# Partial rotary embedding of the dilated heads: a half-turn on TensorE instead of a VectorE shuffle

### What is the reference?

```python
def partial_rope(x, positions):
    inv_freq = ROPE_THETA_2 ** (-jnp.arange(0, ROT_DIM, 2, dtype=jnp.float32) / ROT_DIM)   # ROT_DIM = 32
    ang = positions.astype(jnp.float32)[..., None] * inv_freq
    cos = jnp.cos(ang)[:, :, None, :]
    sin = jnp.sin(ang)[:, :, None, :]
    xr = x[..., :ROT_DIM].astype(jnp.float32)
    x1, x2 = xr[..., :ROT_DIM // 2], xr[..., ROT_DIM // 2:]
    rot = jnp.concatenate([x1 * cos - x2 * sin, x2 * cos + x1 * sin], axis=-1)
    return jnp.concatenate([rot.astype(x.dtype), x[..., ROT_DIM:]], axis=-1)
```

### What was edited?

The turn is a product with a constant 32x32 matrix of 0, 1 and -1, queued on TensorE behind a unit of weights; VectorE multiplies its result, read from PSUM, by the sine. The shuffle and the one negation of a half of the sine go away, and GpSimd's in-place multiply waits for the product instead of the shuffle.

```diff
+    half = np.zeros((32, 32), np.float32)
+    for i in range(16):
+        half[i + 16, i] = -1.0
+        half[i, i + 16] = 1.0
...
-    dil = []
+    dil = [("half", half)]
...
-        def pe_none(n):
-            for _ in range(n):
+        def pe_half(e, x, hf, br):
+            buf = (dq if x == "q" else dk)[hf % 2]
+            o = claim(e, SIDE, "half", x, hf, br)
+            e.wait_ge(*at("out", "lin", ("d" + x, hf), br))
+            mm(e, o[0:32, 0:512], dc["half"][0:32, :], buf[0:32, 2 * br:2 * br + 2, :].rearrange("p a b -> p (a b)"),
+               True, True).then_inc(*up("pe_dil", ("ps", "half", x, hf, br)))
+
+        def pe_halves(e, x, hf):
+            e.wait_ge(*at("const dil"))
+            for br in range(3):
+                pe_half(e, x, hf, br)
                 yield
...
-                pe_linear(e, ("dk", hf), of_H, None, itertools.chain(pe_none(3), pairs), [1, 1, 1, 1, 1, 0, 0, 1])
+                halves = pe_halves(e, "q", hf)
+                pe_linear(e, ("dk", hf), of_H, None, itertools.chain(halves, pairs), [1, 1, 1, 1, 1, 0, 0, 1])
+                run_on(halves, 99)
+                halves = pe_halves(e, "k", hf)
                 pe_linear(e, ("dv", hf), lambda kt, i, w, y: (H[y][:, kt, (i % 2) * 128:(i % 2 + 1) * 128],
                                                               w[:, (i // 2) * 256:(i // 2 + 1) * 256]),
-                          None, itertools.chain(pe_none(3), pairs), [1, 1, 1, 1, 1, 0, 0, 0])
+                          None, itertools.chain(halves, pairs), [1, 1, 1, 1, 1, 0, 0, 0])
+                run_on(halves, 99)
...
             for br in range(3):
                 n = nhalf[0]
                 nhalf[0] += 1
-                v, o = (dq if x == "q" else dk)[hf % 2][0:32, 2 * br:2 * br + 2, :], two(rt[n % 2][0:32, :])
-                if n == 0:
-                    e.wait_ge(*at("sine", 1))
-                    e.tensor_scalar(sin2[0:16, :], sin2[0:16, :], -1.0, None, ALU.mult).then_inc(*up("dve_dil"))
+                e.wait_ge(*at("sine", 1))
                 if n >= 2:
                     e.wait_ge(*at("half", n - 2))
-                e.wait_ge(*at("out", "lin", ("d" + x, hf), br))
-                e.stream_shuffle(o, v, [(i + 16) % 32 for i in range(32)]).then_inc(*up("dve_dil", ("half turned", n)))
-                e.wait_ge(*now("dve_dil"))
-                e.tensor_tensor(o, o, sin2.unsqueeze(1).to_broadcast([32, 2, T]), ALU.mult).then_inc(*up("dve_dil", ("sin part", n)))
+                e.wait_ge(*at("ps", "half", x, hf, br))
+                e.tensor_tensor(two(rt[n % 2][0:32, :]), two(ps("half", x, hf, br)[0:32, :]),
+                                sin2.unsqueeze(1).to_broadcast([32, 2, T]), ALU.mult).then_inc(
+                    *up("dve_dil", ("out", "half", x, hf, br), ("sin part", n)))
                 yield
...
-                        e.wait_ge(*at("half turned", n))
+                        e.wait_ge(*at("ps", "half", x, hf, br))
                         e.tensor_tensor(v, v, cos2.unsqueeze(1).to_broadcast([32, 2, T]), ALU.mult).then_inc(*up("pool_dil"))
```

More of the change, by code:

```diff
@@ L395, in activation @@
     def activation(self, *a, **k):
-        return self
-    def stream_shuffle(self, *a, **k):
         return self
@@ L2511, in dve_dilated @@
                         e.wait_ge(*at("ps", "dt2", (u - 3) // 4, (u - 3) % 4))
-                    if u == 0:
-                        e.wait_ge(*at("const dil"))
                     e.wait_ge(*at("ps", "ds1", hf, i))
```

### What did one profiled run look like?

One profiled execution on the slowest core, in us unless ns is written; L12 is line 12 of the kernel. 1 busy time (PEld: TensorE's weight loads), 2 busy tenths in 40 slices (PEclk: granted clock), 3 DMA queues, 4 the chain that ended last, 5 costly groups with the idle time before them and its releaser, 6 DMA issues.

```text
span 3034.2 us, 51240 instructions
## 1 busy us (share of the span) xinstructions
PE 2918.3 (96%) x22624; PEld 2746.7 (91%) x22624; DVE 1851.4 (61%) x2161; ACT 1306.7 (43%) x1414; POOL 198.7 (7%) x201
## 2 busy tenths in 40 slices
PE   6999989998999999999999999999999999999998
PEld 2689878788988998899999999898899999999998
DVE  6745766677866544447566555596547665466653
ACT  7723343333533333334444345645434443344444
POOL 0000101000000000001131130003000000000000
PEclk8999999998999999999999999999999999999999
DMA  8745655465665554444544444350245555555553
GB/s 353 292 156 199 215 182 192 145 256 182 225 243 206 204 194 165 139 153 156 177 165 169 167 155 154 125 181 29 70 153 186 190 182 189 185 189 187 180 183 138
DMA packets 90846, 547.09 MB, mean 180 GB/s; under 512 B 10592, under 2 KB 10752, under 8 KB 45696
## 3 DMA queue, kind: packets, MB, share of 16 engines
q1 hardware_dynamic: 69408, 465.86, 43.2%
q0 software_dynamic: 18432, 67.12, 6.2%
q10 hardware_dynamic: 2784, 10.83, 0.9%
HBM read 541.67 MB, written 2.10 MB: 179 GB/s over the span
## 4 chain that ended last, share of the span: by engine, by line
PE 68%; DVE 5%; ACT 2%; issue 1%; ACTq 0%; DVEq 0%
PE bank L713 67%; DVE r L2069 1%; ACT r L1407 1%; PE bank L1035 0%; DVE f L2630 0%; ACT f L1740 0%; DVE f L2627 0%; DVE f L2566 0%; DVE f L2643 0%; DVE f L2390 0%; DVE f L2619 0%; PE bank L775 0%; DVE f L2407 0%; ACT L1728 0%; DVE r L2413 0%
## 5 line engine op out<-in xcount | busy, mean ns | idle before, releaser
L713 PE MATMUL bank<-r,r 128*128 128x256 f32 (+3 forms) x19888 | 2516.2, 288 | 51.5 <-DVE r L2069 28.9
L713 PEld LDWEIGHTS bank<-r,r 128*128 128x128 f32 (+2 forms) x19888 | 2398.1, 188 | 145.4 <-issue 62.0
L2069 DVE TENSOR_TENSOR r<-f,r 128x2048 fp32r<-128x2048 f32 (+3 forms) x478 | 1036.3, 2170 | 847.9 <-ACT r L1407 847.0
L1407 ACT CAST r<-f 128x2048 fp32r<-128x2048 f32 (+3 forms) x478 | 851.6, 1785 | 914.6 <-PE bank L713 722.0
L713 PE MATMUL bank<-f,f 128*128 128x128 f32 (+14 forms) x2286 | 402.1, 320 | 31.5 <-DVE f L2200 6.7
L713 PEld LDWEIGHTS bank<-f,f 128*128 128x128 f32 (+5 forms) x2286 | 310.5, 192 | 80.2 <-issue 33.0
L2105 DVE SCALAR_TENSOR_TENSOR f<-f,f,f 128x512 f32<-128x512 f32 x240 | 179.5, 748 | 30.9 <-DMA f<-in_later 25.4
L2566 DVE SCALAR_TENSOR_TENSOR f<-f,f,f 128x255 f32<-128x255 f32 (+1 forms) x272 | 132.6, 490 | 8.8
L1424 ACT COPY f<-bank 128x512 f32<-128x512 f32 (+2 forms) x141 | 80.7, 589 | 120.3 <-PE bank L713 114.4
L2897 POOL DMA_DIRECT2D f<-in_later x128 | 67.8, 529 | 932.3 <-DVE f L2105 753.7
L2906 POOL TENSOR_TENSOR f<-f,f 32x512 f32<-32x512 f32 x24 | 55.6, 2315 | 698.7 <-DVE f L2500 698.7
(11 more groups left out here) (222 smaller groups left out, 900.6 us busy)
## 6 DMA issues: line engine op xcount, KB each, us to landing
f<-in_units SPq DMA_DIRECT2D x346, 1024.0 KB, 4.8
f<-in_units SPq DMA_DIRECT2D x120, 768.0 KB, 4.3
f<-in_later POOLq DMA_DIRECT2D x128, 512.0 KB, 4.6
f<-in_units SPq DMA_DIRECT2D x8, 576.0 KB, 4.0
f<-in_x ACTq DMA_DIRECT2D x2, 1024.0 KB, 12.7
f<-in_ctx ACTq DMA_DIRECT2D x2, 1024.0 KB, 11.4
f<-in_x_turned ACTq DMA_DIRECT2D x1, 2048.0 KB, 12.4
f<-in_units SPq DMA_DIRECT2D x2, 800.0 KB, 4.3
```

Of the source, the lines that this page charges most:

```text
L713: return e.matmul(o, lhsT, rhs, start=start, stop=stop, skip_group_check=True)
L1407: e.copy(unit_view(high[HIGH_OF[u]][1], u), unit_view(raw[RAW_OF[u]][0], u)).then_inc(*up("w_hi", ("hi", u)))
L2069: e.tensor_tensor(unit_view(raw[RAW_OF[u]][1], u), unit_view(raw[RAW_OF[u]][0], u), unit_view(high[HIGH_OF[u]][1], u).bitcast(F32), ALU.su ...
```

### How fast was the old version?

| | |
|---|---|
| median of 3 runs | 3033.48 us (3008.57 to 3036.01) |
| profiled execution: time, span | 3036.01 us, 3034.2 us |
| TensorE busy | 2918.3 us, 96% |
| TensorE weight load busy | 2746.7 us, 91% |
| VectorE busy | 1851.4 us, 61% |
| ScalarE busy | 1306.7 us, 43% |
| GpSimd busy | 198.7 us, 7% |
| mean granted TensorE clock | 0.978 |
| chain that ended last | TensorE 68%, VectorE 5%, ScalarE 2% |

### What did the forecast say?

The prediction took TensorE to bound the stage of the dilated projections; 24 products at 0.96 to 1.07 us add 23 to 26 us, with little waiting, giving 3057 us, 0.8% slower, from 3033 to 3066.

### Did it help?

The edit cost 0.79% of the run time.

The kernel with the product took 3043.89 us in the median of 20 runs (3030.95 to 3069.37), the kernel before 3015.58 us in 20 (3006.15 to 3046.05). The ratio on record is 1.0079 with a 95% interval of 1.0054 to 1.0103: slower by 24 us, give or take 7 (0.0079 x 3015.6, and the interval's ends); the two medians themselves lie 28.3 us apart. The times of each kernel fall into two groups with nothing between them (before, 11 runs up to 3017.48 us and 9 from 3031.17 us on; after, 13 up to 3047.70 us and 7 from 3056.45 us on), and group by group the medians lie 31.6 and 27.4 us apart.

A forecast was written before the change was run, and what follows sets the result against it.

The forecast's parts named there:

- VectorE's time is worth nothing here: Dilated projections: VectorE has some 50 us free per 120 us slice, so removing 18 us of shuffles buys nothing.
- The price of the product: TensorE's queue in the dilated projections: each added 32x32 product over 512 fp32 columns costs 0.96 to 1.07 us.
- 32 rows and columns are no cheaper than 64 or 128: Added products on TensorE: the smaller tile was not expected to be cheaper, as the column count sets these durations.
- the sum: TensorE's queue in the dilated projections: 24 products at 0.96 to 1.07 us each add 23 to 26 us.
- little waiting on top: Dilated projections: little waiting expected beyond the products' own price, as the first product's copies are done at 1412.5 us.
- VectorE's wait would be absorbed: Low half of weights, made two units ahead: should absorb VectorE's wait for the product and a multiply of about 1 us.
- The rival: Added products cost no more than single-pass ones of 512 columns, 0.24 us: 6 us in all, 3039 us; no separate chance.

### Why was the prediction nearly right, and where it fell short?

The main cause of the measured outcome: the turn moved from VectorE, an engine with time to spare, into the queue of TensorE, the one engine that has none. Each product holds TensorE for 0.97 us, and the two hand-overs, from the regular 128x128 matmuls to it and back, add 0.20 us; 24 of them make 28 us, and the stage of the dilated projections grew from 503.5 to 531.4 us. With the shuffle kept and such products added whose result nobody read, the stage took 530.8 us; with neither shuffle nor product it took 502.0 us and the kernel's ratio to before was 1.0004.

- That VectorE's time is worth nothing here held. Taking out 18 us of shuffles without putting a product in moved the stage by 1.5 us.
- The price of the product held. It was forecast at 0.96 to 1.07 us from the rotation of the query heads (64x64 over 512 columns) and from the fp32 products over 256 columns, and measured at 0.97. That 32 rows and columns are no cheaper than 64 or 128 held too: 1.04 us of busy time a call beside 1.07 for both others. Halving the columns took 0.43 us off a call.
- The step that fell short is the sum, 24 products at their own price or 23 to 26 us, with "little waiting on top". TensorE did not wait for another engine, but the sum had no term for the hand-overs: 0.09 us into the product and 0.11 us out of it, 4.8 us in all. Over the whole kernel this can't be seen, since the timed difference of 24 us has an interval of 16 to 31; in the stage, 27.9 us, it can. The price had been read from busy times, which don't show it: around a 64x64 product over 512 columns, early in the kernel before, the last regular matmul started 0.21 us ahead, where regular neighbours start 0.12 us apart, and the weight loader stood 0.81 us.
- So the smaller tile is the dearer one in the queue. Each 32x32 product costs 0.31 us beyond the price of its columns (the 0.20 us of hand-overs and 0.11 us within the 0.97), 7.4 us for 24; full-size 128x128 fp32 products in the same stage cost at most 0.01 us beyond theirs.
- That VectorE's wait would be absorbed held: it waits 1.9 us for each product, and TensorE waited for the half of the weights that VectorE makes only 0.9 us in all, ahead of the first product.
- The rival, a product at the price of an fp32r product over 512 columns, a single pass of 0.24 us, would have cost 6 us. It fell: a product issued a second time behind the first added 0.86 us for 512 columns, 1.68 ns a column, four times the 0.42 ns that one cycle takes at 2.4 GHz. The Trainium skill's page "FP8 and Floating Point Precision", section "TensorE Precision Notes", says that a true fp32 product takes four passes through the array; the run agrees.
- The forecast of 3057 us stood on a median of 3033.48 us from three runs, two of them above 3031 us; 20 runs, 11 of them under 3018 us, gave 3015.58 us. The forecast ratio, 1.008, is the part to compare, and that the measured one is 1.0079 is in part luck: the stage's 27.9 us are 0.93% of 3015.58, as the 28.3 us between the medians are 0.94%, more than a sum without the hand-overs gives.

### What carries over to other kernels?

Before moving small work to TensorE, look at the stage where it will run: with TensorE at 99% busy and its weights ready, all that was put into its queue here came out at the end, and relief of an engine with 40% free brought nothing. Price an inserted product from the last regular matmul before it to the second one after it, not by its records alone: here 17% of the price lay in the hand-overs. As full-size fp32 products showed none, the turn as a 128x128 product padded with zeros would by these rows cost 0.86 us instead of 1.17, an estimate that was not run. And compare stages, cut out by the same two events in both traces, since two spans can differ by more elsewhere than the change is worth.

### What did the runs show of the hardware?

At a granted clock of 1.00 throughout, the same stream of 128x128 products over 256 columns ran at one of two paces in the feed-forward stage: 113.3 ns from start to start (3532 matmuls in 400 us) in the profile of the change, and 117.7 ns (3398) in that of the kernel before. Which one an execution gets there was not tied to the product: the kernel without one had the faster pace, the one with unread products the slower. The difference is large: behind the stage of the dilated projections (from the issue of the delta constants to the end) the two profiles with the slower pace took 1162 and 1165 us, the other four 1136 to 1138, which is about as much as the change itself is worth. Nor does a pace belong to a whole execution, for in an earlier stage the same two profiles have it the other way round (after the stretch and its length come TensorE's busy time and, in brackets, its matmuls), before:

```profile
790.00:840.00 50.00, 50.00 (x444) 50.00 (x443) 36.38 (x41) 22.61 (x18) 3.70 (x7) 1.00 0.73 262
```

and after:

```profile
790.00:840.00 50.00, 50.00 (x427) 50.00 (x427) 35.22 (x41) 22.54 (x18) 3.69 (x7) 1.00 0.67 247
```

What chooses the pace was not tried and stays open.

In cycles of 2.4 GHz the two paces are 272 and 282. The Trainium skill's page "TensorE: Matmul & The Clock Gate", section "Back-to-back issue gap", gives 262 cycles for 256 columns as the isolated gap from one product to the next; in the stream here every product has a weight load of its own, and both paces lie above that figure.

Behind a 32x32 fp32 product among regular 128x128 ones the next weight load did not start early: the weight loader stood 0.84 us at each of the 24, until the product ended. Behind full-size 128x128 fp32 products in the same stage it did start early, and next to no time was lost (0.01 us at most). So it is not fp32 alone that costs the hand-over. The small products seen with one (32x32, 64x64) are all fp32, and whether a 32x32 product in fp32r would pay it was not tried.
